# The low parts of the rounded weight slabs made by VectorE alone in the stage of the past rows

### What does this kernel compute?

```python
h = _rmsnorm(x, norm_attn)
hq, hf, hi, hg, dq, dk, dv, mq, gl = _split_in(h @ w_in)          # all float32
qa, ka, lfa, va = _hgrn_inputs(hq, hf, hi, lb)                     # ka = 1 - fg, fg = lb + (1-lb)*sigmoid(hf)
oa, s_new = _hgrn_scan(hgrn_s0, qa, ka, lfa, va, min(CHUNK, L))    # needs the state after the past rows
# differential attention over all visible rows, two softmax maps of each head
p = jax.nn.softmax(jnp.where(visible, logits, -jnp.inf), axis=-1)
w = p[:, :, 0] - lam * p[:, :, 1]
o = jnp.einsum('bhqk,bhkv->bhqv', w, v)
```

### What does the change do?

`dve_share` now gives VectorE the whole of every split slab from the fourth on (slab 0 stays at three quarters, the other early one at a half). As VectorE must make these low parts at some place of its program, four calls of `rest_w_dve` are added: DV of the next pair in `window_state`, HI (in the last pair HF_PAST) at the third value product, and slab 4 of the pair ahead of `join(p, 1)` or, in the last pair, ahead of `join(p, 0)`. GpSimd's calls stay and find no share of theirs from the fourth slab on.

```diff
 def dve_share(n):
     if not in_parts(n):
         return 0
-    if n == 0 or SLABS[n][0] == "DK" and n >= EARLY:
+    if n == 0:
         return SLAB // 4 * 3
-    return SLAB // 2 if n < EARLY else SLAB if n >= LATE else 0
+    return SLAB // 2 if n < EARLY else SLAB
@@ def window_state(p)
             key(p + 1, 1, 0)
             rows_out(p + 1, "V", 4)
+            g.rest_w_dve(dve, slab(p + 1, 2))
             log_low(p)
@@ def last_pair(p)
             own_max(p, 0)
             rows_out(p, "I", 4)
+            g.rest_w_dve(dve, slab(p, 4))
             join(p, 0)
             own_max(p, 1)
             join(p, 1)
@@ the loop over pairs
                 if j == 2 and p < LAST:
                     rows_out(p, "I", 4)
+                if j == 2:
+                    g.rest_w_dve(dve, slab(p, 3))
@@
             rows_out(p, "I", 2)
+            g.rest_w_dve(dve, slab(p, 4))
             join(p, 1)
```

### What did one profiled run look like?

How to read it: one execution, slowest core, us unless ns; L and a number is a source line. 1 busy time by engine, 2 the same in 40 slices (tenths; PEclk the granted TensorE clock), 3 DMA queues, 4 the chain that set the end, 5 groups by cost and what they waited for, 6 DMA issues and landing times.

```text
span 890.9 us, 17173 instructions; the slowest of 8 cores (882.6 to 890.9 us)
## 1 busy us (share of the span) xinstructions
PE 868.5 (97%) x7464; PEld 833.3 (94%) x7464; DVE 371.3 (42%) x601; ACT 280.1 (31%) x476; POOL 171.1 (19%) x209
## 2 busy tenths in 40 slices
PE   4999999999999999999999989999999999999997
PEld 4998999999999989999899989999999999999996
DVE  4745427345164451643664439743101112333422
ACT  6622243221432214421452673233400002333301
POOL 0376012241131420230200226100000001210000
PEclk9999999999999999999999989999999999999999
DMA  8955312223113221131107954447988787777680
GB/s 224 241 157 152 103 50 73 93 69 103 49 54 114 70 82 50 68 113 61 48 1 236 320 202 169 148 158 219 350 314 260 264 270 253 267 255 249 192 261 33
DMA packets 29946, 142.39 MB, mean 160 GB/s; under 512 B 6223, under 2 KB 10327, under 8 KB 16305
## 3 DMA queue, kind: packets, MB, share of 16 engines
q1 hardware_dynamic: 24177, 128.23, 44.1%
q0 software_dynamic: 4032, 11.96, 4.9%
q10 hardware_dynamic: 1664, 1.11, 0.4%
HBM read 135.13 MB, written 7.73 MB: 160 GB/s over the span
## 4 chain that ended last, share of the span: by engine, by line
PE 91%; DMA 5%; SPq 1%; DVE 1%; ACT 1%; issue 0%; DVEq 0%; ACTq 0%
PE banks L366 28%; PE banks L383 10%; PE banks L385 10%; PE banks L384 10%; PE banks L2487 5%; PE banks L357 4%; PE banks L358 3%; PE banks L359 3%; DMA weight_stage<-in_weights 3%; PE banks L1315 2%; PE banks L1347 2%; PE banks L1419 1%; PE banks L1336 1%; PE banks L1998 1%; DMA scratch_base_state<-base_state 1%; PE banks L1251 1%
## 5 line engine op out<-in xcount | busy, mean ns | idle before, releaser
L383 PE MATMUL banks<-weight_part_high,h_parts_all 128*128 128x256 f32 x736 | 206.2, 280 | 0.0
L385 PE MATMUL banks<-weight_part_high,h_parts_all 128*128 128x256 f32 x736 | 203.6, 277 | 0.0
L384 PE MATMUL banks<-weight_part,h_parts_all 128*128 128x256 f32 x736 | 203.5, 276 | 0.0
L383 PEld LDWEIGHTS banks<-weight_part_high,h_parts_all 128*128 128x128 f32 x736 | 138.2, 188 | 4.9 <-issue 4.7
L384 PEld LDWEIGHTS banks<-weight_part,h_parts_all 128*128 128x128 f32 x736 | 138.3, 188 | 0.0
L385 PEld LDWEIGHTS banks<-weight_part_high,h_parts_all 128*128 128x128 f32 x736 | 138.2, 188 | 0.0
L322 POOL TENSOR_TENSOR weight_part<-weight_stage,weight_part_high 128x2048 fp32r<-128x2048 f32 (+2 forms) x16 | 65.4, 4087 | 211.2 <-ACT weight_part_high L314 104.7
L366 PE MATMUL banks<-own_h,weight_stage 128*128 128x146 f32 x576 | 78.6, 295 | 3.6 <-DMA weight_stage<-in_weights 3.6
L366 PEld LDWEIGHTS banks<-own_h,weight_stage 128*128 128x128 f32 x576 | 75.7, 195 | 4.6 <-DMA weight_stage<-in_weights 3.8
L357 PE MATMUL banks<-h_parts_all,weight_part_high 128*128 128x256 f32 (+1 forms) x192 | 54.7, 285 | 0.0
L358 PE MATMUL banks<-h_parts_all,weight_part_high 128*128 128x256 f32 (+1 forms) x192 | 54.1, 282 | 0.0
(11 more groups left out here) (426 smaller groups left out, 1727.2 us busy)
## 6 DMA issues: line engine op xcount, KB each, us to landing
weight_stage<-in_weights SPq DMA_DIRECT2D x52, 1024.0 KB, 6.6
weight_stage_high<-in_weights SPq DMA_DIRECT2D x22, 1024.0 KB, 6.8
weight_stage_late<-in_weights SPq DMA_DIRECT2D x19, 1024.0 KB, 6.6
weight_stage_late<-in_weights SPq DMA_DIRECT2D x6, 704.0 KB, 5.7
weight_stage<-in_weights SPq DMA_DIRECT2D x6, 704.0 KB, 5.3
x_stage<-in_x_t SPq DMA_DIRECT2D x8, 521.0 KB, 8.1
cached_k_t<-in_cache_k_t POOLq DMA_DIRECT2D x4, 1024.0 KB, 6.1
cached_v<-in_cache_v POOLq DMA_DIRECT2D x4, 1024.0 KB, 6.1
```

Of the source, the lines that this page charges most:

```text
L383: pe.matmul(out, xh[:, k, rows], wh[:, k, :], start=(k == 0), stop=False)
L384: pe.matmul(out, xh[:, k, rows], wl[:, k, :], start=False, stop=False)
L385: ins = pe.matmul(out, xl[:, k, rows], wh[:, k, :], start=False, stop=(k == KT - 1))
```

### What were the times without the change?

| what | value |
|---|---|
| time, median of 3 runs | 890.16 us (890.11 to 891.55) |
| the profiled execution, own time | 892.69 us |
| its span on the slowest core (core 3) | 890.9 us |
| spans of the other cores | 882.6 to 887.5 us |
| TensorE busy | 868.5 us (97%) |
| VectorE busy | 371.3 us (42%) |
| ScalarE busy | 280.1 us (31%) |
| GpSimd busy | 171.1 us (19%) |
| chain that ended last: TensorE's share | 91% |

### What did the forecast say?

The prediction took TensorE to bound the stage of the past rows. It added 5.6 us of standstill in the last pair and 1.8 us of lowered clock to 890.2 us, giving 897.6 us, between 894.5 and 900.5.

### Did it help?

The edit cost 0.82% of the run time.

| what | before | after |
|---|---|---|
| time, median of 3 runs | 890.16 us | 898.43 us (897.82 to 899.36) |
| ratio to before, 95% interval | | 1.0082 [1.0062, 1.0103] |
| span of the slowest core, spans of the others | 890.9, 882.6 to 887.5 | 895.8, 890.6 to 895.7 |
| busy: TensorE, VectorE, GpSimd | 868.5, 371.3, 171.1 | 867.2, 388.6, 116.6 |
| exp_own(3, 0) to the last state's eviction, mean of 8 cores | 57.25 us | 64.70 us |

The change makes the kernel 8.3 us slower. GpSimd lost 54.5 us of busy time and VectorE gained only 17.3 us, and yet the time went up: neither figure sets the end. In the experiments some executions had one die running slower; the times given for them are of those without.

The account below looks back on a forecast made before the run.

Parts of the forecast that it names:

- The gap would be 5.6 us: Last pair, before join(3, 0)'s transposes: rounding ends 428.95, plus 2.27 low part, plus 2.51 join; TensorE idle about 5.6 us.
- the way named for a time that isn't slower: Last pair: ScalarE's rounding comes early enough to fit the gap before the join; 890.2 us, chance within 0.2% 0.04.
- TensorE waits in this stage for transfers only: Stage of the past rows: TensorE busy without a gap, sizeable waits only for a transfer, 0.4 us inside, 3.6 us after.
- Nothing later gives the time back: After the last pair's gap: TensorE is full to the stage's end, where the next transfers start, so 5.6 us stay.
- The clock would cost 1.8 us more: Behind the last pair's gap: granted clock falls to 0.50, F2 runs at half speed for a few microseconds, 1.8 us.
- The sum, 897.6 us: Whole kernel: 890.2 before, plus 5.6 for the gap, plus 1.8 for the clock, giving 897.6 us.
- The first three pairs would not wait: First three pairs: each 2.27 us low part falls mostly in gaps where VectorE waited anyway, so TensorE should not wait.
- something that the forecast put at nothing: GpSimd's slow subtractions: off TensorE's path, so taking them away wins nothing by itself.

### Why was the prediction right, and where its reasons were thin?

The main cause: in the last pair of heads the change put the low part of the slab HI ahead of `join(3, 0)` in VectorE's in-order program. That low part needs ScalarE's rounding of HI, which stands behind the eviction of the product F1, so the join, which combines the two softmax maps for TensorE's transposes and whose input had been ready since 421.8 us, waited for something it doesn't use and started at 431.9 us. TensorE, which is busy without a gap from 60 us up to there, stood still for 5.7 us. With that low part moved two steps down, behind `own_max(3, 1)` (the next row maxima), and all else of the change kept, the ratio to the time before is 1.0005 [0.9991, 1.0020]; with that low part alone moved to VectorE ahead of the join, and nothing else of the change, the wait is again 5.7 us.

- *The gap would be 5.6 us: the end of the rounding, plus 2.27 us for the low part, plus 2.51 us for the join.* Right. It was 5.7 us on all eight cores, with 2.29 us for the low part. With only the wait for the rounding left ahead of the join, and the low part made two steps later, the gap was 3.5 us, so the wait is about 3.5 us of it and the work 2.2 us.
- *It is the wait behind the rounding that makes the work matter.* With ScalarE rounding HI ahead of the two evictions, and VectorE's program unchanged, the same 2.29 us and the join ended 0.57 us before the second scores, behind which the transposes come, and the ratio was 1.0007 [0.9994, 1.0021]. This was the way named for a time that isn't slower; the kernel did not have that order.
- *TensorE waits in this stage for transfers only, 0.4 us inside it.* Right on the core that the forecast read, but for the start. It left out a wait of 11.8 us for a transfer at the very start of the kernel; it was 11.8 us on the slowest core before and after, so it bears on nothing here.
- *Nothing later gives the time back.* Right: the stretch from ScalarE's `exp_own(3, 0)` to its eviction of the last state, at the end of the stage, grew from 57.25 to 64.70 us on average, which is more than the gap. Behind it the cores took 410.57 us on average before and 410.46 us after.
- *The clock would cost 1.8 us more.* Right in size. The granted clock fell to 0.50 in the gap, the 1.2 GHz level, and was still there for the first microseconds of work. With the gap filled by 48 matmuls whose product is overwritten it stayed at 1.00 and that stretch took 63.05 us, so the clock costs 64.70 - 63.05 = 1.65 us on average, 1.25 to 2.41 us by core, and 0.11 us more if the overrun of the filling is taken off. The forecast had only one other stretch at 0.50 to go by, 3 us of it behind a transfer wait of 3.6 us, and gave no working for its 1.8 us. That it came so close is in part luck: on one core it would have been 0.6 us off.
- *The sum, 897.6 us.* Measured 898.43 us. The stretch explains 64.70 - 57.25 = 7.45 us on the average core; the other 0.8 us lie inside the interval of the ratio (5.5 to 9.2 us) and are put down to no cause. The time is that of the slowest core, and which core that is changes from one execution to the next.
- *The first three pairs would not wait, as the low parts fall in gaps of VectorE.* The outcome is right, TensorE is busy for the whole 359 us from 60 us to the last pair. The reason is wrong in one place. In `window_state`, between two pairs, the added low part falls in no gap; it was paid for by something that the forecast put at nothing, that GpSimd no longer subtracts at the same time. Before, in the window ahead of the last pair, core 3:

```profile
376.96 4.81 DVE L975 TENSOR_TENSOR log_forget_lo<-log_forget,log_forget_hi 128x1792 fp32r<-128x1792 f32 x1
...
375.28 4.61 POOL L322 TENSOR_TENSOR weight_part<-weight_stage,weight_part_high 128x2048 fp32r<-128x2048 f32 x1 [16.14 <-PE banks L1279]
```

After, in the same window, core 2:

```profile
377.68 2.27 DVE L322 TENSOR_TENSOR weight_part<-weight_stage,weight_part_high 128x2048 fp32r<-128x2048 f32 x1
379.88 2.00 DVE L975 TENSOR_TENSOR log_forget_lo<-log_forget,log_forget_hi 128x1792 fp32r<-128x1792 f32 x1
```

  The same subtraction of VectorE took 4.81 us beside GpSimd and 2.00 us without, and so in all three windows of this kind. With the new one in front of it the two take from 377.68 to 381.88 us, 4.2 us, less than the 4.81 us before.

### What carries over to other kernels?

An engine's program is a queue: an operation put ahead of another lends it all of its own waits. Before moving work to an engine with plenty of idle time, ask of each new place not only whether the duration fits a gap but when its inputs are ready, and which operation that TensorE waits for stands behind it. Here one of several added places was wrong, and moving it two steps down cost nothing. And when TensorE has no other gap, price a gap of a few microseconds above its length, since the clock may fall in it and come back only after it: here 5.7 us of gap cost 7.45 us.

### What did the runs show of the hardware?

- A subtraction of GpSimd that has started holds up some operations of VectorE. A 128x1024 product with a scalar took VectorE 4.64 us beside it and 0.75 us elsewhere; a 128x1792 subtraction 4.81 us and 2.00 us. By the records the latter runs only when GpSimd's ends: 375.28 + 4.61 = 379.89, and VectorE's ended at 381.77, 1.9 us later. The Trainium skill, page "SBUF — State Buffer", section "SBUF: two separate sides", says that an instruction of VectorE in a 2-port mode, or with two inputs in SBUF (this one only against an instruction of GpSimd that reads SBUF), and one of GpSimd take a shared pair of ports as an exclusive lock, and that the one that starts later blocks for the other's whole instruction; the traces agree, with 3.9 us and 2.8 us added. Not everything is held: 18x256 additions with one input in `banks`, which is PSUM (line 909), took 0.86 us for two beside the same subtraction of GpSimd and without it.
- A gap of 5.7 us on TensorE lowered the granted clock on all eight cores, and a gap of 3.5 us on seven of eight; the eighth showed 1.00 throughout. Where it fell to 0.50, the 1.2 GHz level, it cost 1.3 to 2.8 us of further time. With 48 matmuls in the gap of 5.7 us it stayed at 1.00 on all eight.
- VectorE stayed idle for 6.53 us with a ready join behind a waiting subtraction. The Trainium skill, page "PSUM — Partial Sum Buffer", section "Engine vs sequencer instructions", calls the queues of ScalarE, VectorE and GpSimd strictly first in, first out; the trace agrees.
